# The tail of a decoder block: row sums, scaling and writes moved between engines

## The chip, the cores and the metric

The kernel runs on one core of one Trainium2 chip. The metric is device time in microseconds for one execution. Before the change three runs gave 615.2, 617.19 and 616.26 us, median 616.26. The engines are called TensorE (PE), VectorE (DVE), ScalarE (ACT), GpSimd (POOL) and SyncE (SP), with the profile's names in brackets.

## The reference, cut to what matters

One layer of a decoder over 512 tokens of 1024 columns: a mixer with three kinds of heads, then a mixture of experts with two of 32 experts per token, then a final norm. The change is in the last two steps: the sum of the experts' outputs with the residual, and the final norm.

```python
def reference(x, ...):
    for l in range(DEPTH):
        h = rms_norm(x, norm1_w[l])
        x = x + hybrid_mixer(h, w_in[l], ...)
        h = rms_norm(x, norm2_w[l])
        x = x + hier_moe(h, ...)          # top-2 experts of a group, weighted
    return rms_norm(x, final_norm_w)

def rms_norm(x, w):
    y = x * lax.rsqrt(jnp.mean(x * x, axis=-1, keepdims=True) + NORM_EPS)
    return y * w
```

## The kernel before, in words

Each engine has a program of its own, written out by hand; engines meet at semaphores, and an engine that waits holds up everything behind it in its program. The order of the code is the order of execution on each engine.

**Expert loop.** The 32 experts are worked off in 16 units of two experts (`unit(p, u)`). A unit gathers up to 64 tokens per expert, multiplies them by w1 and w3 (lines 1151 and 1166), forms the hidden rows on VectorE (line 2148), multiplies by w2 (line 1192), and leaves weighted rows in `oy` (line 2170). GpSimd scatters the rows of units 0 to 14 to the DRAM tensor `yd` (line 1645), which has two slots of 512 rows, one for each of a token's two experts. SyncE's queue streams the weights in (lines 636 to 646, 718 to 720).

**Tail.** The last unit's rows do not go through DRAM. Once the scatters have landed, SyncE reads `yd` back as four tiles `yt[t]` of 128 tokens, each [128, 2, 1024]: both slots of a token (line 732). For each tile the kernel adds slot 0, slot 1 and the last unit's contribution. That last part is a product of the one-hot matrix `selT` with `oy[1]` on TensorE, two PSUM banks of 512 columns per tile, `LAST[t]` (line 1204).

- For tiles 0 and 1 GpSimd adds slot 1 to slot 0 over all 1024 columns (line 1669), for tiles 2 and 3 TensorE adds slot 1 into the PSUM banks by a product with the identity (line 1210).
- VectorE adds the two PSUM banks to slot 0 (line 2220), which gives the sum of the tile.
- ScalarE squares the sum with a running total (line 1508) and takes the root (line 1510).
- VectorE's `finish(t)` takes the reciprocal `rf` (line 2205) and multiplies sum, `rf` and the final norm's weights in two halves of 512 columns into slot 1 (line 2209). It runs one tile behind the additions.
- SyncE writes each half to the output when it is there (line 737).

The final norm's weights are wanted as a row repeated on 128 partitions. TensorE makes it by eight small products (`norm_rows`, line 1127) into PSUM banks 1 and 2 (`FNB`). They stand at the head of unit 15, the last one.

Of the kernel before, what the change touches and what calls it, by code (L numbers as in the profile page):

```python
# [28 lines left out]
ACT = mybir.ActivationFunctionType  # L29
ALU = mybir.AluOpType  # L30
AX_X = mybir.AxisListType.X

P = 128
D = 1024
S = 512
T = S // P
KC = D // P
# [221 lines left out]
def build(nc, consts, x, n1w, w_in, foxb, convw, alog, dtb, gnw, w_out, n2w, rgw, rgb, rew, reb,  # L259
          ew1, ew3, ew2, fnw, out):  # L260
    KB = 1024
# [11 lines left out]
    with ExitStack() as ctx:  # L273
        def at(name, shape, offset, dt=F32):
            return nc.alloc_sbuf_tensor_at(name, shape, dt, offset=BASE + offset)

        def sem(name):
            return ctx.enter_context(nc.semaphore(name))
# [9 lines left out]
        tri, ident, strict = const("tri"), const("ident"), const("strict")  # L288
# [110 lines left out]
        pb = [ctx.enter_context(nc.psum_tensor(f"bank{i}", [P, 512], F32)) for i in range(8)]  # L399
# [22 lines left out]
        s_out = sem("s_out")  # L422
# [48 lines left out]
        W1_AT = [125 * KB, 93 * KB, 29 * KB, R3]  # L471
# [15 lines left out]
        oy = [at(f"oy{i}", [P, D], oy0 + 4 * i * KB) for i in range(2)]  # L487
# [17 lines left out]
        yt = [at(f"yt{i}", [P, 2, D], W1_AT[2] + 8 * KB * i) for i in range(T)]  # L505
        jk = at("jk", [P, D], W1_AT[0])
        selT = at("selT", [P, S], W1_AT[0] + 4 * KB)
        zt = at("zt", [P, D], R3 + 32 * KB)
        rv4 = lambda a, n, w: (rtA if n == 0 else rtB)[:, a:a + T * w].rearrange("p (t n) -> p t n", t=T)
        Wt, rank, oh1, oh2, LG = rv4(0, 0, NE), rv4(128, 0, NE), rv4(256, 0, NE), rv4(384, 0, NE), rv4(512, 0, NG + NE)  # L510
# [26 lines left out]
        xt_full = sem("xt_full"); xt_ready = sem("xt_ready"); up_full = sem("up_full"); gate_full = sem("gate_full"); sa_ready = sem("sa_ready"); loop_self = sem("loop_self"); next_rank = sem("next_rank"); pool_step = sem("pool_step")  # L537
        hid_ready = sem("hid_ready"); ht_full = sem("ht_full"); ht_ready = sem("ht_ready")
        oyA = sem("oyA"); oyB = sem("oyB"); scattered = [sem(f"scattered{i}") for i in range(2)]; s_fn = sem("s_fn")
        s_y = [sem(f"s_y{t}") for t in range(T)]  # L540
        s_zero = sem("s_zero"); zero_set = sem("zero_set"); gw_ready = sem("gw_ready"); tok_ready = sem("tok_ready"); rows_half = sem("rows_half"); first_half = sem("first_half"); w3_half = sem("w3_half"); fn_full = sem("fn_full"); w1_half = sem("w1_half"); w2_half = sem("w2_half"); down_half = sem("down_half")
        selt_full = sem("selt_full"); last_full = sem("last_full"); yy_done = sem("yy_done")
        FNB = (1, 2)
# [28 lines left out]
        def _(sp):  # L572
# [155 lines left out]
            sp.wait_ge(slots_freed, n * PAIRS + 1)  # L728
            sp.wait_ge(scattered[0], n * 128 + 16)
            sp.wait_ge(scattered[1], n * 128)  # L730
            for t in range(T):
                sp.dma_start(yt[t][:, :, :], yd.ap().rearrange("(k t p) d -> t p k d", k=2, p=P)[t]).then_inc(s_y[t], 16)
            for t in range(T):
                for i in range(2):
                    sp.wait_ge(fin_done, 2 * t + i + 1)
                    cs = slice(i * 512, (i + 1) * 512)
                    sp.dma_start(outv[t][:, cs], yt[t][:, 1, cs]).then_inc(s_out, 16)
            sp.wait_ge(s_out, 32 * T)

        @block.tensor  # L740
        def _(pe):
# [383 lines left out]
            def norm_rows(chunks):  # L1125
                for c in chunks:
                    m = pe.matmul(pb[FNB[c // HK]][:, (c % HK) * P:(c % HK + 1) * P],
                                  ident[0:KC, c:c + 1].broadcast_to([KC, P]), fnr[:, :], start=True, stop=True,
                                  skip_group_check=True)
                return m  # L1130

            def unit(p, u):
# [6 lines left out]
                if u == PAIRS - 1:  # L1139
                    pe.wait_ge(idx_ready, U + 2)  # L1140
                    for t in range(T):
                        m = pe.transpose(pb[0][:, t * P:(t + 1) * P], sel[:, t, :, :].rearrange("p a n -> p (a n)"), ident)
                    m.then_inc(selt_full, 1)
                    pe.wait_ge(s_fn, 16)
                    norm_rows(range(KC)).then_inc(fn_full, 1)
                pe.wait_ge(w1_full[u % 4], (p * 4 + u // 4) * 16 + 16)
                pe.wait_ge(sa_ready, U + 1)
                for c in range(KC):
# [49 lines left out]
            for t in range(T):  # L1198
                for i, b in enumerate(LAST[t]):
                    if t == 0:  # L1200
                        pe.wait_ge((oyA, oyB)[i], n * PAIRS + 1)
                    if t == T - 1 and i == 0:
                        pe.wait_ge(acc_done, 1)
                    m = pe.matmul(pb[b][:, :], selT[:, t * P:(t + 1) * P], oy[1][:, i * 512:(i + 1) * 512], start=True, stop=t < 2)
                if t < 2:
                    m.then_inc(last_full, 1)
            for t in (2, 3):
                pe.wait_ge(s_y[t], 16)
                for i, b in enumerate(LAST[t]):
                    m = pe.matmul(pb[b][:, :], ident, yt[t][:, 1, i * 512:(i + 1) * 512], start=False, stop=True)  # L1210
                m.then_inc(last_full, 1)

        def weight_high(e, g):
            e.wait_ge(raw_full[g % 3], 16 * (g // 3 + 1))
# [9 lines left out]
        def _(act):  # L1224
# [279 lines left out]
            passes(act, unit, lambda p: turned(p * PAIRS))  # L1504
            act.activation(PDT[0:1, 0:1], eps[0:1, :], ACT.Sqrt)
            for t in range(T):
                act.wait_ge(acc_done, t + 1)
                act.activation(jk[:, :], yt[t][:, 0, :], ACT.Square, accum_out=ssf[:, t:t + 1]).then_inc(ssf_done, 1)
                act.wait_ge(ssf_done, 2 * t + 1)
                act.activation(ssf[:, t:t + 1], ssf[:, t:t + 1], ACT.Sqrt, scale=1.0 / D, bias=eps).then_inc(ssf_done, 1)  # L1510

        @block.gpsimd
        def _(pool):
# [150 lines left out]
                gather(p * PAIRS + 2, 2)  # L1664

            n = passes(pool, unit, start)
            for t in (0, 1):
                pool.wait_ge(s_y[t], 16)
                pool.tensor_tensor(yt[t][:, 0, :], yt[t][:, 0, :], yt[t][:, 1, :], ALU.add).then_inc(yy_done, 1)

        @block.vector
        def _(dve):
            cnt = [0]

            def link(ins):
                cnt[0] += 1
                ins.then_inc(dve_self, 1)
                dve.wait_ge(dve_self, cnt[0])
# [519 lines left out]

            passes(dve, unit, start)

            dve.wait_ge(fn_full, 1)

            def finish(t):
                dve.wait_ge(ssf_done, 2 * t + 2)
                dve.reciprocal(rf[:, t:t + 1], ssf[:, t:t + 1]).then_inc(rf_done, 1)
                dve.wait_ge(rf_done, t + 1)
                for i, b in enumerate(FNB):
                    cs = slice(i * 512, (i + 1) * 512)
                    dve.scalar_tensor_tensor(out=yt[t][:, 1, cs], in0=yt[t][:, 0, cs], scalar=rf[:, t:t + 1], in1=pb[b][:, :],
                                             op0=ALU.mult, op1=ALU.mult).then_inc(fin_done, 1)  # L2210

            for t in range(T):
                if t < 2:
                    dve.wait_ge(yy_done, t + 1)
                else:
                    dve.wait_ge(s_y[t], 16)
                dve.wait_ge(last_full, t + 1)
                for i, b in enumerate(LAST[t]):
                    cs = slice(i * 512, (i + 1) * 512)
                    j = dve.tensor_tensor(yt[t][:, 0, cs], pb[b][:, :], yt[t][:, 0, cs], ALU.add)  # L2220
                j.then_inc(acc_done, 1)
                if t:
                    finish(t - 1)
            finish(T - 1)


_INS = ["x", "norm1_w", "w_in", "fox_forget_bias", "gdn_conv_w", "gdn_a_log", "gdn_dt_bias", "gdn_norm_w", "w_out",
# [30 lines left out]
```

## Time and profile before

| what | value |
|---|---|
| median of three runs | 616.26 us (615.2 to 617.19) |
| profiled execution | 615.13 us, span 613.2 us, granted clock 0.995 |
| busy over the span | PE 583.5 us (95%), DVE 239.4 (39%), ACT 199.2 (32%), POOL 182.7 (30%) |
| read-back of `yd` | 4 DMAs of 1024 KB, first issued at 589.71 us |
| output writes | 8 DMAs of 256 KB, 2.0 us each from issue to landing |
| idle time of VectorE before line 2220 | 4.4 us, both times until GpSimd's line 1669 |

Times in the rows are microseconds from the span's start unless marked ns. In a chain each piece is what the next one waited for. In a timeline a row gives start, duration, engine, line, operation, output and inputs, and in brackets how long the engine had idled and what ended it. `x2` stands for two instructions shown as one. TensorE is busy for 95% of the span, but its share says nothing about the tail, where the work goes round between four engines.

### The profile page before, as it was taken

To read this page: it belongs to the slowest core of one execution; us is meant where nothing else is said; L and a number is where in the kernel's file an instruction comes from. 1 tells how busy PE (TensorE), PEld (TensorE's weight loads), DVE (VectorE), ACT (ScalarE), POOL (GpSimd) and SP (SyncE) were. 2 spreads that over 40 slices of the span, in tenths; PEclk is the share of its full clock that TensorE was granted. 3 is DMA by queue.
4 is the path that set the end of the run, shared out by engine and by line. 5 is a ranking of instruction groups with operands and counts; after the bars stand their busy time and mean duration, and the time that the engine had idled before them with its cause. 6 is when DMAs were issued, how large, how long until landed. Compare 5 with 4: busy or idle time off the path is not lost.

```text
span 613.2 us, 12016 instructions
## 1 busy us (share of the span) xinstructions
PE 583.5 (95%) x4930; PEld 448.6 (73%) x4930; DVE 239.4 (39%) x588; ACT 199.2 (32%) x437; POOL 182.7 (30%) x126
## 2 busy tenths in 40 slices
PE   7999999999999999999999999999999999987994
PEld 4997887799998888866689998666566565654641
DVE  6235453582116712277542146323332232321116
ACT  7344545533323352534635321111111121111113
POOL 1433344173178423432363301111112111120011
PEclk9999999999999999999999999999999999999999
DMA  9665443421221122002698878999999999999986
GB/s 333 212 175 169 142 127 111 138 71 37 71 71 36 36 71 71 1 2 87 273 364 311 315 257 320 355 422 427 429 422 422 426 428 422 421 429 424 417 347 238
DMA packets 45001, 150.62 MB, mean 246 GB/s; under 512 B 8569, under 2 KB 29777, under 8 KB 38291
## 3 DMA queue, kind: packets, MB, share of 16 engines
q1 hardware_dynamic: 40352, 141.67, 61.0%
q0 software_dynamic: 4528, 8.15, 3.6%
q8 instruction: 40, 0.66, 0.4%
q14 instruction: 15, 0.11, 0.1%
q10 hardware_dynamic: 66, 0.03, 0.0%
HBM read 141.69 MB, written 16.27 MB: 258 GB/s over the span
## 4 chain that ended last, share of the span: by engine, by line
PE 68%; DMA 16%; DVE 9%; issue 3%; ACT 2%; POOL 1%; POOLq 0%; SPq 0%; DVEq 0%; ACTq 0%
PE bank L778 30%; PE bank L802 9%; DMA w<-in_expert_w_dram 7%; PE bank L1192 6%; DMA xg<-h2d,tok 5%; PE bank L1151 5%; PE bank L1166 5%; PE bank L1104 2%; PE bank L1090 2%; DVE Dm L1835 1%; DMA yd<-oy,dst 1%; PE bank L1084 1%; PE bank L1060 1%; DMA raw<-in_w_in_dram 1%; PE bank L909 1%
## 5 line engine op out<-in xcount | busy, mean ns | idle before, releaser
L1523 POOL TENSOR_TENSOR wlo<-raw,whi 128x1024 fp32r<-128x1024 f32 (+1 forms) x25 | 59.9, 2398 | 95.7 <-ACT whi L1221 95.7
L778 PE MATMUL bank<-wlo,hHi 128*128 128x256 f32 (+2 forms) x224 | 64.9, 290 | 0.0
L1645 POOL DMA_INDIRECT yd<-oy,dst x15 | 15.1, 1010 | 162.7 <-DVE oy L2170 162.7
L1151 PE MATMUL bank<-w,xT 128*64 128x256 f32 x512 | 59.9, 388 | 3.9 <-issue 3.9
L778 PE MATMUL bank<-whi,hHi 128*128 128x256 f32 (+1 forms) x208 | 59.9, 288 | 3.4 <-DVE cacc L1735 1.4
L1192 PE MATMUL bank<-w,hidT 128*64 128x512 f32 x256 | 58.5, 598 | 1.6 <-ACT hidT L1500 1.6
L1166 PE MATMUL bank<-w,xT 128*64 128x256 f32 x512 | 58.2, 380 | 1.8 <-DMA w<-in_expert_w_dram 1.8
L1151 PEld LDWEIGHTS bank<-w,xT 128*64 128x64 f32 x512 | 38.4, 140 | 28.5 <-issue 12.4
L778 PE MATMUL bank<-whi,hLo 128*128 128x256 f32 (+1 forms) x208 | 58.7, 282 | 0.0
L1166 PEld LDWEIGHTS bank<-w,xT 128*64 128x64 f32 x512 | 37.0, 137 | 20.2 <-DMA w<-in_expert_w_dram 2.7
L2148 DVE SCALAR_TENSOR_TENSOR hid<-bank,slot,sa 128x256 f32<-128x256 f32 x16 | 10.8, 677 | 95.0 <-issue 92.5
L778 PE MATMUL bank<-hHi,wlo 128*128 128x512 f32 x112 | 44.1, 393 | 0.0
L1221 ACT ACTIVATE whi<-raw 128x1024 fp32r<-128x1024 f32 (+1 forms) x25 | 26.6, 1062 | 52.1 <-PE bank L778 50.5
L1495 ACT ACTIVATE sa<-bank,slot 128x256 f32<-128x256 f32 x16 | 7.6, 474 | 108.8 <-PE bank L1151 108.8
L778 PEld LDWEIGHTS bank<-whi,hHi 128*128 128x128 f32 x208 | 39.2, 188 | 4.9 <-DVE cacc L1735 1.8
L778 PEld LDWEIGHTS bank<-wlo,hHi 128*128 128x128 f32 x224 | 42.2, 188 | 0.5
L778 PEld LDWEIGHTS bank<-whi,hLo 128*128 128x128 f32 x208 | 39.1, 188 | 0.0
L1192 PEld LDWEIGHTS bank<-w,hidT 128*64 128x64 f32 x256 | 17.2, 136 | 29.8 <-issue 27.2
L778 PE MATMUL bank<-hHi,whi 128*128 128x512 f32 x96 | 38.2, 398 | 0.0
L778 PE MATMUL bank<-hLo,whi 128*128 128x512 f32 x96 | 37.8, 394 | 0.0
L778 PE MATMUL bank<-whi_tight,hHi 128*128 128x256 f32 (+1 forms) x112 | 36.9, 330 | 0.5 <-issue 0.4
L1735 DVE SCALAR_TENSOR_TENSOR cacc<-bank,PCW,cacc 128x511 f32<-128x511 f32 (+2 forms) x36 | 26.4, 747 | 23.5 <-ACT cacc L1301 22.4
(377 smaller groups left out, 1122.8 us busy)
## 6 DMA issues: line engine op xcount, KB each, us to landing
w<-in_expert_w_dram SPq DMA_DIRECT2D x43, 2048.0 KB, 22.2
raw<-in_w_in_dram SPq DMA_DIRECT2D x24, 512.0 KB, 3.9
w<-in_expert_w_dram SPq DMA_DIRECT2D x10, 1024.0 KB, 8.5
yd<-zt SPq DMA_DIRECT2D x8, 512.0 KB, 5.2
yt<-yd SPq DMA_DIRECT2D x4, 1024.0 KB, 9.3
raw<-in_w_in_dram SPq DMA_DIRECT2D x6, 520.0 KB, 7.1
X<-in_x_dram SPq DMA_DIRECT2D x4, 512.0 KB, 5.8
raw<-in_w_out_dram SPq DMA_DIRECT2D x4, 512.0 KB, 3.4
```

The source lines that it names most:

```text
L778: m = pe.matmul(o, l, r, start=(at == 0 and c == 0 and i == 0), stop=(at == parts - 1 and kc == chunks[-1] and i == 2), skip_group_check=True)
L802: return pe.matmul(o, l, r, start=True, stop=True)
L1090: m = pe.matmul(pb[0][:, at + a:at + b], rows[:, t, :, :], TG[:, t, q:q + 1, a:b], start=(t == 0), stop=(t == T - 1), skip_group_check=True)
L1104: m = pe.transpose(pb[1 + c // 4][:, (c % 4) * P:(c % 4 + 1) * P], xg[s][:, c * P:(c + 1) * P], ident)
L1151: m = pe.matmul(pb[3][r, 0:FF], xT[:, c, r], w1[u % 4][:, e, c * FF:(c + 1) * FF], start=(c == 0), stop=(c == KC - 1), skip_group_check=True)
L1166: m = pe.matmul(pb[7][r, 0:FF], xT[:, c, r], w3[u % 4][:, e, c * FF:(c + 1) * FF], start=(c == 0), stop=(c == KC - 1), skip_group_check=True)
L1192: m = pe.matmul(pb[5 + n][r, :], hidT[:, c, r], w2[s][:, n, (2 * e + c) * 512:(2 * e + c + 1) * 512], start=(c == 0), stop=(c == 1), skip_ ...
L1221: e.activation(high_of(g), raw_of(g), ACT.Copy).then_inc(whi_done, 1)
L1523: pool.tensor_tensor(low_of(g), raw_of(g), high_of(g).bitcast(F32), ALU.subtract).then_inc(wlo_done, 1)
L1645: pool.indirect_dma_start(yd.ap()[:, :], bass.IndirectOffsetOnAxis(ap=dst_i[o][:, 0:1].bitcast(U32), axis=0), oy[o][:, :], None, bounds_ch ...
L1735: j = dve.scalar_tensor_tensor(out=a[:, s:S], in0=psum(name)[:, 0:S - s], scalar=PCW[:, 3 - s, blk:blk + 1], in1=a[:, s:S], op0=ALU.mult, ...
L2148: dve.scalar_tensor_tensor(out=hid[:, :, :].rearrange("q c p -> q p c"), in0=v(pb[7][:, 0:FF]), scalar=slot[:, u, 1:2], in1=v(sa[:, :]), o ...
```

## The change

- **TensorE**: `norm_rows` leaves unit 15 and follows tile 1's `selT` products in the tail. Tile 2 no longer gets its slot 1 from TensorE; for tile 3 each half is added as soon as its own read has landed.
- **SyncE**: tile 3 is read in two halves of 512 columns. Tile 1 is written as a whole, in one DMA, after tile 2 and ahead of tile 3.
- **GpSimd**: for tiles 0, 1 and 2 it adds columns 512 to 1023 of slot 1 to slot 0. Then it multiplies the sum of tile 1 by the norm row.
- **ScalarE**: after tile 0's root it copies the norm row from PSUM to a new SBUF tile `fnb`. After tile 3's root it multiplies tile 1's product by `rf` of tile 1.
- **VectorE**: for tiles 0, 1 and 2 it adds columns 0 to 511 of slot 1 to slot 0. It keeps the products of tiles 0, 2 and 3; of tile 1 it takes the reciprocal alone.

```diff
@@ tiles
+        fnb = at("fnb", [P, D], W1_AT[0] + 8 * KB)
@@ SyncE
-            for t in range(T):
-                sp.dma_start(yt[t][:, :, :], yd.ap().rearrange("(k t p) d -> t p k d", k=2, p=P)[t]).then_inc(s_y[t], 16)
-            for t in range(T):
+            rows = yd.ap().rearrange("(k t p) d -> t p k d", k=2, p=P)
+            for t in range(T - 1):
+                sp.dma_start(yt[t][:, :, :], rows[t]).then_inc(s_y[t], 16)
+            sp.dma_start(yt[T - 1][:, :, 0:512], rows[T - 1][:, :, 0:512]).then_inc(s_y[T - 1], 16)
+            sp.dma_start(yt[T - 1][:, :, 512:D], rows[T - 1][:, :, 512:D]).then_inc(s_last, 16)
+            for n, t in enumerate((0, 2, 3)):
+                if t == 3:
+                    sp.wait_ge(fin_act, 1)
+                    sp.dma_start(outv[1], yt[1][:, 1, :]).then_inc(s_out, 16)
                 for i in range(2):
-                    sp.wait_ge(fin_done, 2 * t + i + 1)
+                    sp.wait_ge(fin_done, 2 * n + i + 1)
                     cs = slice(i * 512, (i + 1) * 512)
                     sp.dma_start(outv[t][:, cs], yt[t][:, 1, cs]).then_inc(s_out, 16)
@@ TensorE, unit 15
-                    pe.wait_ge(s_fn, 16)
-                    norm_rows(range(KC)).then_inc(fn_full, 1)
@@ TensorE, tail
-                    m = pe.matmul(pb[b][:, :], selT[:, t * P:(t + 1) * P], oy[1][:, i * 512:(i + 1) * 512], start=True, stop=t < 2)
-                if t < 2:
+                    m = pe.matmul(pb[b][:, :], selT[:, t * P:(t + 1) * P], oy[1][:, i * 512:(i + 1) * 512], start=True, stop=t < T - 1)
+                if t < T - 1:
                     m.then_inc(last_full, 1)
-            for t in (2, 3):
-                pe.wait_ge(s_y[t], 16)
-                for i, b in enumerate(LAST[t]):
-                    m = pe.matmul(pb[b][:, :], ident, yt[t][:, 1, i * 512:(i + 1) * 512], start=False, stop=True)
-                m.then_inc(last_full, 1)
+                if t == 1:
+                    pe.wait_ge(s_fn, 16)
+                    norm_rows(range(KC)).then_inc(fn_full, 1)
+            for i, (b, landed) in enumerate(zip(LAST[T - 1], (s_y[T - 1], s_last))):
+                pe.wait_ge(landed, 16)
+                pe.matmul(pb[b][:, :], ident, yt[T - 1][:, 1, i * 512:(i + 1) * 512], start=False, stop=True).then_inc(last_full, 1)
@@ ScalarE
             for t in range(T):
-                act.wait_ge(acc_done, t + 1)
+                act.wait_ge(acc_done, t + 1 if t < T - 1 else T + 1)
                 act.activation(jk[:, :], yt[t][:, 0, :], ACT.Square, accum_out=ssf[:, t:t + 1]).then_inc(ssf_done, 1)
                 act.wait_ge(ssf_done, 2 * t + 1)
                 act.activation(ssf[:, t:t + 1], ssf[:, t:t + 1], ACT.Sqrt, scale=1.0 / D, bias=eps).then_inc(ssf_done, 1)
+                if t == 0:
+                    act.wait_ge(fn_full, 1)
+                    for i, b in enumerate(FNB):
+                        j = act.activation(fnb[:, i * 512:(i + 1) * 512], pb[b][:, :], ACT.Copy)
+                    j.then_inc(fnb_done, 1)
+            act.wait_ge(z_done, 1)
+            act.wait_ge(rf_done, 2)
+            act.activation(yt[1][:, 1, :], yt[1][:, 1, :], ACT.Copy, scale=rf[:, 1:2]).then_inc(fin_act, 1)
@@ GpSimd
-            for t in (0, 1):
+            for t in range(T - 1):
                 pool.wait_ge(s_y[t], 16)
-                pool.tensor_tensor(yt[t][:, 0, :], yt[t][:, 0, :], yt[t][:, 1, :], ALU.add).then_inc(yy_done, 1)
+                pool.tensor_tensor(yt[t][:, 0, 512:D], yt[t][:, 0, 512:D], yt[t][:, 1, 512:D], ALU.add).then_inc(yy_done, 1)
+            pool.wait_ge(fnb_done, 1)
+            pool.wait_ge(acc_done, 2)
+            pool.tensor_tensor(yt[1][:, 1, :], yt[1][:, 0, :], fnb[:, :], ALU.mult).then_inc(z_done, 1)
@@ VectorE
-            dve.wait_ge(fn_full, 1)
-            def finish(t):
+            def root(t):
                 dve.wait_ge(ssf_done, 2 * t + 2)
                 dve.reciprocal(rf[:, t:t + 1], ssf[:, t:t + 1]).then_inc(rf_done, 1)
+            def finish(t):
+                root(t)
                 dve.wait_ge(rf_done, t + 1)
...
-            for t in range(T):
-                if t < 2:
-                    dve.wait_ge(yy_done, t + 1)
-                else:
-                    dve.wait_ge(s_y[t], 16)
-                dve.wait_ge(last_full, t + 1)
-                for i, b in enumerate(LAST[t]):
-                    cs = slice(i * 512, (i + 1) * 512)
-                    j = dve.tensor_tensor(yt[t][:, 0, cs], pb[b][:, :], yt[t][:, 0, cs], ALU.add)
-                j.then_inc(acc_done, 1)
-                if t:
-                    finish(t - 1)
-            finish(T - 1)
+            def add_last(t, i):
+                cs = slice(i * 512, (i + 1) * 512)
+                return dve.tensor_tensor(yt[t][:, 0, cs], pb[LAST[t][i]][:, :], yt[t][:, 0, cs], ALU.add)
+            for t in range(T - 1):
+                dve.wait_ge(s_y[t], 16)
+                link(dve.tensor_tensor(yt[t][:, 0, 0:512], yt[t][:, 0, 0:512], yt[t][:, 1, 0:512], ALU.add))
+                dve.wait_ge(last_full, t + 1)
+                add_last(t, 0)
+                dve.wait_ge(yy_done, t + 1)
+                add_last(t, 1).then_inc(acc_done, 1)
+                if t == 1:
+                    dve.wait_ge(fnb_done, 1)
+                    finish(0)
+            root(1)
+            for i in range(2):
+                dve.wait_ge((s_y[T - 1], s_last)[i], 16)
+                dve.wait_ge(last_full, T + i)
+                add_last(T - 1, i).then_inc(acc_done, 1)
+            finish(2)
+            finish(3)
```

VectorE's program from the first addition of tile 1 to the additions of tile 2, before. `yt_189` to `yt_192` are tiles 0 to 3, `rtA` holds the roots and reciprocals, `bank` is a PSUM bank; behind each row stand the semaphores it waits for.

```order
L2220 TENSOR_TENSOR yt_190<-bank,yt_190 128x512 [waits last_full,yy_done]
L2220 TENSOR_TENSOR yt_190<-bank,yt_190 128x512
L2205 RECIPROCAL rtA<-rtA 128x1 [waits ssf_done]
L2209 SCALAR_TENSOR_TENSOR yt_189<-yt_189,rtA,bank 128x512 [waits rf_done]
L2209 SCALAR_TENSOR_TENSOR yt_189<-yt_189,rtA,bank 128x512
L2220 TENSOR_TENSOR yt_191<-bank,yt_191 128x512 [waits last_full,s_y2]
L2220 TENSOR_TENSOR yt_191<-bank,yt_191 128x512
L2205 RECIPROCAL rtA<-rtA 128x1 [waits ssf_done]
```

The same place now, with the line numbers of the changed kernel:

```order
L2237 TENSOR_TENSOR yt_190<-yt_190 128x512 [waits s_y1]
L2233 TENSOR_TENSOR yt_190<-bank,yt_190 128x512 [waits last_full,dve_self]
L2233 TENSOR_TENSOR yt_190<-bank,yt_190 128x512 [waits yy_done]
L2221 RECIPROCAL rtA<-rtA 128x1 [waits ssf_done,fnb_done]
L2228 SCALAR_TENSOR_TENSOR yt_189<-yt_189,rtA,bank 128x512 [waits rf_done]
L2228 SCALAR_TENSOR_TENSOR yt_189<-yt_189,rtA,bank 128x512
L2237 TENSOR_TENSOR yt_191<-yt_191 128x512 [waits s_y2]
L2233 TENSOR_TENSOR yt_191<-bank,yt_191 128x512 [waits last_full,dve_self]
L2233 TENSOR_TENSOR yt_191<-bank,yt_191 128x512 [waits yy_done]
L2221 RECIPROCAL rtA<-rtA 128x1 [waits ssf_done]
```

Each of tiles 1 and 2 has got an addition of its own ahead of the two PSUM additions, with both inputs in SBUF, and the second PSUM addition waits for GpSimd's half.

SyncE's program at the end, before (`out_dram` is the output):

```order
L732 DMA yt_191<-yd 128x2x1024
L732 DMA yt_192<-yd 128x2x1024
L737 DMA out_dram<-yt_189 128x512 [waits fin_done] x2
L737 DMA out_dram<-yt_190 128x512 [waits fin_done] x2
L737 DMA out_dram<-yt_191 128x512 [waits fin_done] x2
L737 DMA out_dram<-yt_192 128x512 [waits fin_done] x2
```

And now:

```order
L735 DMA yt_191<-yd 128x2x1024
L736 DMA yt_192<-yd 128x2x512
L737 DMA yt_192<-yd 128x2x512
L745 DMA out_dram<-yt_189 128x512 [waits fin_done] x2
L745 DMA out_dram<-yt_191 128x512 [waits fin_done] x2
L741 DMA out_dram<-yt_190 128x1024 [waits fin_act]
L745 DMA out_dram<-yt_192 128x512 [waits fin_done] x2
```

Tile 1's write has moved from second place to third, is one DMA of twice the size, and waits for ScalarE and not for VectorE.

## Rows read from the trace of the kernel before

**Rows 1.** Chain of waits in order of time, its last pieces (start, duration, what).

```profile
581.89 7.80 DMA yd<-oy,dst
589.71 5.20 DMA yt<-yd
595.00 2.33 POOL yt L1669
...
607.64 1.16 ACT jk L1508 x2
...
608.82 0.30 ACT rtA L1510
```

**Rows 2.** Read-backs of yd: all four, then the second, then the third alone.

```profile
L732 SPq DMA_DIRECT2D yt<-yd x4: 383/470/1078, 589.7 to 591.2; - x4
...
DMA to landing us min/median/max: 5.2/9.3/12.3
...
L732 SPq DMA_DIRECT2D yt<-yd x1: 470/470/470, 590.1 to 590.1; - x1
DMA to landing us min/median/max: 8.3/8.3/8.3
...
L732 SPq DMA_DIRECT2D yt<-yd x1: 470/470/470, 590.6 to 590.6; - x1
DMA to landing us min/median/max: 10.4/10.4/10.4
```

**Rows 3.** Timeline of the tail, VectorE.

```profile
600.90 1.29 DVE L2220 TENSOR_TENSOR yt<-bank,yt 128x512 f32<-128x512 f32 x2 [2.19 <-POOL yt L1669]
...
602.29 1.41 DVE L2209 SCALAR_TENSOR_TENSOR yt<-yt,rtA,bank 128x512 f32<-128x512 f32 x2
603.61 1.28 DVE L2220 TENSOR_TENSOR yt<-bank,yt 128x512 f32<-128x512 f32 x2
```

**Rows 4.** The same timeline, GpSimd.

```profile
598.51 2.35 POOL L1669 TENSOR_TENSOR yt<-yt 128x1024 f32<-128x1024 f32 x1 [1.18 <-DMA yt<-yd]
```

**Rows 5.** Groups of instructions by form (count, busy us, mean ns, idle before).

```profile
L2117 DVE TENSOR_TENSOR sel<-CT,rtA 128x512 f32<-128x512 f32 x8 | 5.4, 683 | 0.0
...
L1221 ACT ACTIVATE whi<-raw 128x1024 fp32r<-128x1024 f32 x19 | 20.1, 1059 | 41.2 <-PE bank L778 40.7 <-ACT rq L1269 0.2 <-ACT small L1269 0.2
...
L1498 ACT ACTIVATE selT<-bank 128x512 f32<-128x512 f32 x1 | 0.6, 591 | 0.0
```

**Rows 6.** GpSimd and VectorE at one time and apart: timeline, then groups, then line 1735.

```profile
132.00 2.88 POOL L1538 TENSOR_TENSOR qT<-qT,gb 128x512 f32<-128x512 f32 x2
132.33 1.41 DVE L1863 TENSOR_TENSOR Ym<-Nm,CT 64x256 f32<-64x256 f32 x1
...
210.33 0.42 DVE L1863 TENSOR_TENSOR Ym<-Nm,CT 64x256 f32<-64x256 f32 x1
...
L1550 POOL TENSOR_TENSOR Ym<-Dm,CT 128x512 f32<-128x512 f32 x4 | 4.4, 1094 | 9.7 <-ACT Dm L1341 9.7
...
L1735 DVE SCALAR_TENSOR_TENSOR cacc<-bank,PCW,cacc x36: 739/748/752, 51.3 to 115.3; 128x511 f32<-128x511 f32 x12, 128x510 f32<-128x510 f32 x12, 128x509 f32<-128x509 f32 x12
```

**Rows 7.** Output writes: the last one, then the stretch with two in flight (DMA share, GB/s last).

```profile
L737 SPq DMA_DIRECT2D out_dram<-yt x1: 333/333/333, 610.8 to 610.8; - x1
DMA to landing us min/median/max: 2.0/2.0/2.0
...
609.30:610.60 1.30, 0.00 (x0) 0.00 (x0) 1.26 (x3) 0.00 (x0) 0.00 (x0) 1.00 1.01 380
```

**Rows 8.** Unit 15: the norm row's products and what follows, then its w1 weights.

```profile
579.91 2.04 PE L1127 MATMUL bank<-fnr,CT 8*128 8x128 f32 x16
581.88 3.67 PE L1151 MATMUL bank<-w,xT 128*64 128x256 f32 x32
...
L636 SPq DMA_DIRECT2D w<-in_expert_w_dram x1: 434/434/434, 534.2 to 534.2; - x1
DMA to landing us min/median/max: 46.2/46.2/46.2
```

More of the change, by code:

```diff
@@ L539, in build @@
         oyA = sem("oyA"); oyB = sem("oyB"); scattered = [sem(f"scattered{i}") for i in range(2)]; s_fn = sem("s_fn")
+        s_last = sem("s_last"); fnb_done = sem("fnb_done"); z_done = sem("z_done"); fin_act = sem("fin_act")
         s_y = [sem(f"s_y{t}") for t in range(T)]
@@ L730, in _ @@
             sp.wait_ge(scattered[1], n * 128)
-            for t in range(T):
-                sp.dma_start(yt[t][:, :, :], yd.ap().rearrange("(k t p) d -> t p k d", k=2, p=P)[t]).then_inc(s_y[t], 16)
-            for t in range(T):
+            rows = yd.ap().rearrange("(k t p) d -> t p k d", k=2, p=P)
[7 more added lines that the diff above has]
+                    sp.dma_start(outv[1], yt[1][:, 1, :]).then_inc(s_out, 16)
                 for i in range(2):
-                    sp.wait_ge(fin_done, 2 * t + i + 1)
+                    sp.wait_ge(fin_done, 2 * n + i + 1)
                     cs = slice(i * 512, (i + 1) * 512)
                     sp.dma_start(outv[t][:, cs], yt[t][:, 1, cs]).then_inc(s_out, 16)
-            sp.wait_ge(s_out, 32 * T)
+            sp.wait_ge(s_out, 16 * 7)
         @block.tensor
```

## The prediction

> **What bounds the kernel now.** I read the chain of waits first, from its end. After the expert loop it is a chain of single events [rows 1]: the last scatter into yd lands at 589.7 us, tile 0 of yd has been read back at 594.9, GpSimd adds its two rows for 2.33 us, and near the end ScalarE squares the last tile at 607.64 and takes its root until 609.1, which VectorE's last products wait for. So the reader is to see three engines and one DMA queue passing four tiles along; no engine is full there.
>
> The read-backs pace the start [rows 2]. Tile 0 lands at 589.71 + 5.2 = 594.9, tile 1 at 590.1 + 8.3 = 598.4, tile 2 at 590.6 + 10.4 = 601.0, tile 3 at 591.2 + 12.3 = 603.5. I call these L0 to L3; the change leaves the first three alone, and the start of the reads hangs on the scatter, which it does not touch.
>
> VectorE's timeline [rows 3] gives its prices: a pair of PSUM additions 1.28 to 1.29 us, a pair of final products 1.41. It idled 2.19 us for GpSimd's addition of tile 1 and was then nearly continuous. ScalarE's root of a tile, from square to the end of Sqrt, is 607.64 to 609.12, 1.48 us [rows 1]. GpSimd's addition of 1024 columns is 2.35 us [rows 4].
>
> **The change part by part.** The sum is made against the profiled execution, 615.13 us with a span of 613.2; the median of the three runs is 616.26, so I add the difference to that.
>
> *Norm row's products moved.* The eight products left the head of unit 15, where they held TensorE 2.04 us [rows 8]. The weights behind them landed at 534.2 + 46.2 = 580.4, so the unit starts at 580.4 and not 581.88, about 1.5 us earlier. That is worth nothing: its output meets tile 0 of yd, which lands at L0 whatever TensorE does. The products now stand after tile 1's selection products, some 2 us there; cover is the wait for L1. fnb is then ready about 600.3: tile 0's sum ends about 597.6 (L0 + 2.65, worked out below for tile 1), its root 1.48 later, 599.1, plus two PSUM copies of 0.59 [rows 5]. If that cover were gone (unit 15 not earlier), fnb would come about 601.1, still before its first user.
>
> *Halves of the row sum.* GpSimd's 2.35 becomes about 1.09 for 512 columns [rows 6], beside a VectorE addition of 512 columns with both inputs in SBUF, 0.68 [rows 5]. Run side by side they would end L + 1.15. But the trace shows what such a pair does: a VectorE operation of 256 columns with two SBUF inputs takes 0.42 us alone and 1.41 beside GpSimd, and GpSimd's two 512-column products there took 1.44 each instead of 1.09 [rows 6]. VectorE's operations with one SBUF and one PSUM input show nothing of the kind: 36 of them, spread from 51 to 115 us where GpSimd works on and off, all lie between 739 and 752 ns [rows 6]. So I price the pair one after the other: 0.68 + 1.07 = 1.75 after landing.
>
> The Trainium skill, "SBUF — State Buffer", section "Who interferes with whom", says that a VectorE instruction with two SBUF inputs and a GpSimd instruction that reads SBUF share a port by an exclusive lock, and the second to issue waits out the whole of the first. By a mere sharing of bandwidth the sum below would end near +0.7, by the lock at +2.0. The rows go with the lock: sharing by halves would at most double 0.42 to 0.84, and 1.41 is more.
>
> Tile 1 then: VectorE first 598.48 to 599.16, its first PSUM addition to 599.85, GpSimd to 600.25, second addition to 601.0. GpSimd first makes it 601.6. Before it was 602.19: a gain of 0.6 to 1.2. Tile 0's finish, 1.6 us from its reciprocal on, ends 602.6 (603.2).
>
> *Tile 2's own addition.* Before, TensorE added tile 2's second row. Now GpSimd does its half from L2 = 601.1 to 602.2, and VectorE's half is queued behind tile 0's finish, at 602.6.
>
> *One tile's scaling off VectorE.* VectorE loses two products (1.41) and gets three additions in all (2.04). GpSimd gets the product of tile 1 with fnb, 1024 columns, two SBUF inputs, 2.35 us. It waits for tile 1's sum (601.0) and fnb (600.3), and stands behind tile 2's half: it starts at 602.2 and ends at 604.6. VectorE's addition of tile 2 comes at 602.6, 0.4 after it, and by the reading above sits until 604.6. Queued behind it on VectorE are all that is left: both PSUM additions of tile 2, tile 3's, and all last products; ScalarE waits for each. Bounds of this wait: 0 (no collision, or VectorE first) and 2.35 (arriving just behind); I take 2.0, from arrival to the product's end.
>
> Then: addition to 605.3, PSUM pair to 606.6; ScalarE's root of tile 2 606.65 to 608.1; tile 3's pair meanwhile to 608.05; root of tile 3 608.15 to 609.6. Before it ended at 609.1. **+0.5** so far.
>
> *Last tile in halves, and the new last write.* The halves of tile 3 land about 602.3 and 603.5, both long before 606.7: worth nothing while VectorE is late. (If its smaller rows made tile 3 land 0.5 us later, still nothing.) Tile 1's output, though, is now scaled by ScalarE after the root of tile 3: 609.6 + 1.06 [rows 5] + wake-up = 610.7. SyncE's queue puts that 512 KB write ahead of tile 3's two halves. Before, two writes of 256 KB were left at the end: the last was issued at 610.8 and landed 2.0 later, 612.8; a pair in flight moved at 380 GB/s [rows 7], 0.69 us each, so 1.3 of the 2.0 is fixed. Now 1.05 MB is left from 610.75 on: 610.75 + 1.3 + 2.76 = 614.8. Were the 512 KB free, the end would be 609.6 + 3.7 = 613.3 (3.7 is 612.8 less 609.1). Bounds of this term: 0 to 1.7; I take 1.5, because the wait for fin_act and VectorE's first half of tile 3 come within 0.1 us of each other and the bytes have to queue.
>
> Sum: +0.5 + 1.5 = **+2.0**, 617.1 for the profiled execution, 618.2 on the median.
>
> **Rivals.**
> - *VectorE reaches tile 2 before GpSimd's product starts.* Same port, but no long wait: tile 2's sums end at 604.75, root of tile 3 at 607.7, last landing 607.7 + 1.1 + 1.3 + 2.76 = 612.9: no change, 616.3. It decides at L2 − L1: GpSimd starts its product at L2 + 1.2, VectorE arrives at L1 + 4.25, so the gap has to exceed 3.1 us; it was 2.6 [rows 2]. Two other gaps (3.5 and 2.5) show that it moves.
> - *The halves run side by side.* For it: additions with a PSUM input overlap GpSimd unharmed. Against: the 1.41. No wait anywhere: sum of tile 1 at 600.4, tile 2 604.1, root of tile 3 607.05, last landing 612.2: −0.65, 615.6. This is the case on the other side; it decides at whether a 512-column addition beside GpSimd keeps near 0.68.
> - *The same without the write's price.* The 512 KB ride along beside tile 3's halves: 607.05 + 3.7 = 610.8, −2.0, 614.3. Against it the order of SyncE's queue and ScalarE's program, in which the scaling is last.
> - That the change does not do what it says: VectorE is relieved of 1.41 and loaded with 2.04, so the tile moved off it does not make it lighter. That is inside all cases.
>
> **How the numbers follow.** 0.3% of 616.26 is 1.85 us, about what a measurement of this kernel can tell from no change. Forecast 0.62: it lies just beyond that line, with some 0.8 us of doubt: slower 0.35, same 0.27. VectorE first 0.14: same 0.12, the rest 0.01 each way. Side by side 0.14: same 0.10, faster 0.04. Without the write's price 0.10: faster 0.09, same 0.01. Together faster 0.14, same 0.50, slower 0.36. The forecast's own range is 617.2 to 619.4; the range down to 615.2 takes in the next two cases, and 619.5 leaves room for the lock costing its full 2.35 and for the spread of the runs.
>
> **What would show it.** In the changed profile: unit 15's first products at 580.4; VectorE's half of the row sum, or GpSimd's, stretched to about 1.75 for tiles 0 and 1; VectorE's addition of tile 2 recorded at 2 to 2.7 us beside GpSimd's product; root of tile 3 ending near 609.6; tile 1's write issued about 0.1 us ahead of tile 3's first half, and about 4 us between it and the last landing. It is wrong if that addition takes 0.7 us, if the product starts after it, or if the last landing comes less than 3.9 us after tile 3's root.

## The result, and the profile after

| | before | after |
|---|---|---|
| median | 616.04 us (615.14 to 617.19, 14 runs) | 618.18 us (616.94 to 619.45, 14 runs) |
| ratio to before | | 1.0032, 95% interval 1.0024 to 1.0040 |
| profiled execution, span | 615.13, 613.2 us | 618.98, 616.7 us |
| GpSimd's addition of tile 1 to the end of the span | 14.7 us | 16.3 us |

The change makes the kernel 1.5 to 2.5 us slower. Of the 3.5 us between the two profiled spans 2.2 lie ahead of the read-back, which starts at 591.90 and not at 589.71; executions of one kernel differ by that much. So the tail is best measured from an event inside it. I use the start of GpSimd's addition of tile 1, which follows the landing of tile 1 by 0.1 us: 598.51 to 613.2 before [rows 4], 600.37 to 616.7 after. **The tail has grown by 1.64 us.** Of the kernel before there is one profile, so this figure has a spread of its own: counted from the start of the read-back the growth is 1.31 us (23.49 to 24.80), because tile 1 landed 8.7 us after that start before and 8.4 after.

The chain of waits of the changed kernel, its last pieces (start, duration, what), answers to [rows 1]:

```profile
583.96 7.92 DMA yd<-oy,dst
...
592.33 7.97 DMA yt<-yd
...
600.37 1.78 POOL yt L1684
...
604.38 2.67 DVE yt L2237
...
608.39 1.16 ACT jk L1515 x2
...
610.10 1.41 DVE yt L2228 x2
```

A new piece stands in it: VectorE's addition in SBUF (line 2237), 2.67 us, for tile 2. The timeline of the same stretch, with start and duration, shows why; it answers to [rows 3, 4, 6]:

```profile
600.32 0.69 DVE L2237 TENSOR_TENSOR yt<-yt 128x512 f32<-128x512 f32 x1 [1.05 <-DMA yt<-yd]
600.37 1.77 POOL L1684 TENSOR_TENSOR yt<-yt 128x512 f32<-128x512 f32 x1 [1.82 <-DMA yt<-yd]
...
602.18 0.69 DVE L2233 TENSOR_TENSOR yt<-bank,yt 128x512 f32<-128x512 f32 x1 [0.44 <-POOL yt L1684]
...
602.91 1.28 POOL L1684 TENSOR_TENSOR yt<-yt 128x512 f32<-128x512 f32 x1 [0.76 <-DVE yt L2233]
602.98 1.41 DVE L2228 SCALAR_TENSOR_TENSOR yt<-yt,rtA,bank 128x512 f32<-128x512 f32 x2
...
604.14 2.35 POOL L1687 TENSOR_TENSOR yt<-yt,fnb 128x1024 f32<-128x1024 f32 x1
604.30 2.74 DVE L2237 TENSOR_TENSOR yt<-yt 128x512 f32<-128x512 f32 x1
...
607.07 1.29 DVE L2233 TENSOR_TENSOR yt<-bank,yt 128x512 f32<-128x512 f32 x2
...
610.94 0.29 ACT L1517 ACTIVATE rtA<-rtA,CT 128x1 f32<-128x1 f32 x1
611.14 1.13 ACT L1525 ACTIVATE yt<-yt,rtA 128x1024 f32<-128x1024 f32 x1
```

On tile 1 both halves start within 0.05 us; VectorE's takes 0.69 and GpSimd's is stretched from 1.28 to 1.77. On tile 2 GpSimd's product of tile 1 began 0.16 us before VectorE's addition, and the addition is on record for 2.74 us: it ends 0.55 after the product does, a little less than its own length of 0.69. VectorE's products at 602.98, with one input in PSUM, run beside GpSimd at their usual 1.41.

The end of the span is the queue of writes: SyncE's issue of tile 1's write, then both writes of tile 3 (start of the issues, and least, middle and greatest time to landing; answers to [rows 7]):

```profile
L741 SPq DMA_DIRECT2D out_dram<-yt x1: 333/333/333, 612.3 to 612.3; - x1
DMA to landing us min/median/max: 2.7/2.7/2.7
...
L745 SPq DMA_DIRECT2D out_dram<-yt x2: 457/618/778, 612.7 to 613.2; - x2
DMA to landing us min/median/max: 3.0/3.1/3.1
```

The last landing is 613.2 + 3.1 = 616.3, so 4.0 us after tile 1's write was issued and 5.1 after tile 3's root at 611.23. Before, that last distance was 3.7.

### The profile page after: what moved, and what is told of

The parts are those of the page before. It is cut to its first block, busy times and chain, and to the rows that moved or that the text cites. A ratio compares the mean times of both kernels' runs of the same rounds, so it can differ in the third digit from the quotient of the medians.

```text
span 616.7 us, 12018 instructions
## 1 busy us (share of the span) xinstructions
PE 584.2 (95%) x4926; PEld 449.0 (73%) x4926; DVE 242.5 (39%) x589; ACT 201.4 (33%) x440; POOL 185.0 (30%) x128
## 4 chain that ended last, share of the span: by engine, by line
PE 65%; DMA 19%; DVE 8%; issue 3%; ACT 2%; POOL 1%; SPq 0%; DVEq 0%; POOLq 0%; ACTq 0%
PE bank L786 30%; PE bank L810 9%; DMA xg<-h2d,tok 8%; DMA w<-in_expert_w_dram 7%; PE bank L1198 5%; PE bank L1157 4%; PE bank L1172 3%; PE bank L1098 2%; PE bank L1112 2%; DMA yt<-yd 1%; DMA yd<-oy,dst 1%; DVE Dm L1853 1%; PE bank L1092 1%; DMA raw<-in_w_in_dram 1%; PE bank L1068 1%
```

## The experiments

Each ratio is to runs of the kernel before that were taken together with that run; their medians are 616.06, 616.23 and 616.17 us. "Tail" is the distance defined above: 14.7 before, 16.3 changed.

**The long addition taken away.** The changed kernel; GpSimd's product starts only when tile 2 is summed.

```diff
-            pool.wait_ge(acc_done, 2)
+            pool.wait_ge(acc_done, 3)
             pool.tensor_tensor(yt[1][:, 1, :], yt[1][:, 0, :], fnb[:, :], ALU.mult).then_inc(z_done, 1)
```

> The changed kernel, with one number changed: GpSimd's product of tile 1 with the norm row waits for tile 2's sum (acc_done 3) and not for tile 1's. Theory (the two engines shut each other out for whole instructions): VectorE's addition of tile 2 falls from 2.74 us to about 0.7, the root of tile 3 ends 1.8 to 2.0 us earlier after the read-back's start, and tile 1's write still stands last: 616.2 to 616.5, about as before the change. Rival (the long addition only takes up slack, or the loss lies ahead of the tail): addition 0.7 but time stays at 618.2. Rival (half of it is only shared bandwidth): 617.2.

Measured 615.90 us, ratio 0.9999 (0.9987 to 1.0012); tail 14.3 us. In its timeline the addition is short and the product comes later:

```profile
603.77 0.68 DVE L2237 TENSOR_TENSOR yt<-yt 128x512 f32<-128x512 f32 x1
...
605.76 1.27 DVE L2233 TENSOR_TENSOR yt<-bank,yt 128x512 f32<-128x512 f32 x2
...
605.92 2.36 POOL L1687 TENSOR_TENSOR yt<-yt,fnb 128x1024 f32<-128x1024 f32 x1 [2.25 <-DVE yt L2233]
```

The tail lost 2.07 us to nothing but the order of these two instructions, and the time all of the loss. The product now overlaps VectorE's additions that have an input in PSUM, and these keep 1.27 a pair. This theory holds, with a time 0.3 us under its range; shared bandwidth and slack fall. Since tile 1's write still stands late here, the rest of the change gains about what that write costs.

**The late write taken away.** The changed kernel, without tile 1's write; those rows of the output stay unwritten.

```diff
-                    sp.dma_start(outv[1], yt[1][:, 1, :]).then_inc(s_out, 16)
...
-            sp.wait_ge(s_out, 16 * 7)
+            sp.wait_ge(s_out, 16 * 6)
```

> The changed kernel without the 512 KB write of tile 1 (those 128 rows of the output are not written). Theory (the late write queues ahead of tile 3's halves): the last landing comes 1.3 to 1.5 us earlier, 616.7 to 616.9, with VectorE's long addition of 2.7 us as it was. Rival (the write rides along beside the others): no change, 618.2, and each of tile 3's halves lands 2.0 us after its issue either way.

Measured 616.52 us, ratio 1.0012 (1.0000 to 1.0023); tail 15.2 us, 1.1 shorter than the changed kernel's, with the addition of tile 2 still at 2.74. Tile 3's last write in this run:

```profile
L744 SPq DMA_DIRECT2D out_dram<-yt x1: 332/332/332, 610.8 to 610.8; - x1
DMA to landing us min/median/max: 2.1/2.1/2.1
```

It lands 2.1 us after its issue instead of 3.1. The write does queue ahead; its price is 1.1 by the tail and about 1.2 by the two ratios, so the time came out 0.2 us under the range of the theory.

**Norm row's products moved, alone.** The kernel before; only `norm_rows` goes behind tile 1's selection products, and VectorE's wait for it ahead of tile 0's finish.

```diff
-                    pe.wait_ge(s_fn, 16)
-                    norm_rows(range(KC)).then_inc(fn_full, 1)
...
+                if t == 1:
+                    pe.wait_ge(s_fn, 16)
+                    norm_rows(range(KC)).then_inc(fn_full, 1)
```

> The kernel before, with only the norm row's products moved behind tile 1's selection products. Theory: unit 15 starts about 1.5 us earlier against its weights, tile 0 of the read-back comes when it did, time the same as before within 0.3 us (616.0 plus or minus 0.3). Rival (the idle time this leaves on TensorE lowers its clock, or the products delay tile 2's sum by keeping TensorE until after its read-back has landed): 0.5 to 1 us slower.

Measured 616.72 us, ratio 1.0015 (1.0006 to 1.0025); tail 15.5 us. My theory was wrong and the rival's second half right, as TensorE and VectorE show:

```profile
602.83 3.60 PE L1211 MATMUL bank<-yt,CT 128*128 128x512 f32 x8
...
604.82 1.29 DVE L2219 TENSOR_TENSOR yt<-bank,yt 128x512 f32<-128x512 f32 x2 [0.74 <-PE bank L1211]
```

Two microseconds of small products push tile 3's selection products, and behind them the identity products of tile 2, past the landing of tile 2 (601.4); VectorE waits 0.74 us. The granted clock is 1.00 from 580 to 606 us, so the first half of the rival has nothing for it.

**The same products back, in the changed kernel.**

```diff
+                    pe.wait_ge(s_fn, 16)
+                    norm_rows(range(KC)).then_inc(fn_full, 1)
...
-                if t == 1:
-                    pe.wait_ge(s_fn, 16)
-                    norm_rows(range(KC)).then_inc(fn_full, 1)
```

> The changed kernel with the norm row's products put back at the head of unit 15. Alone in the kernel before, moving them cost 0.7 us, because TensorE then came late to tile 2's second row. Theory (in the changed kernel TensorE has no second row of tile 2, and VectorE's long addition ends later than anything TensorE does): same time as the changed kernel, 617.9 to 618.5. Rival (the move costs 0.7 here too): 617.5.

Measured 617.97 us, ratio 1.0028 (1.0016 to 1.0040); tail 16.4 us, addition of tile 2 2.73. The time alone does not settle it, since the rival's 617.5 lies inside the interval too. The tail and VectorE's program do: with the products back the tail is no shorter, and in neither placement does VectorE wait for TensorE at tile 2, which no longer needs identity products. So in the changed kernel the place of these products costs nothing that the profiles show.

**Halves alone.** The kernel before, with tiles 0 and 1 summed in halves.

```diff
-                pool.tensor_tensor(yt[t][:, 0, :], yt[t][:, 0, :], yt[t][:, 1, :], ALU.add).then_inc(yy_done, 1)
+                pool.tensor_tensor(yt[t][:, 0, 512:D], yt[t][:, 0, 512:D], yt[t][:, 1, 512:D], ALU.add).then_inc(yy_done, 1)
...
                 if t < 2:
+                    link(dve.tensor_tensor(yt[t][:, 0, 0:512], yt[t][:, 0, 0:512], yt[t][:, 1, 0:512], ALU.add))
...
+                    if t < 2 and i == 1:
+                        dve.wait_ge(yy_done, t + 1)
```

> The kernel before, with only tiles 0 and 1 summed in column halves on GpSimd and VectorE. Theory (one waits for the other, 1.75 us a pair and not 1.1): tile 1's sum ready about 0.5 us earlier after its landing, and of that little reaches the end, because tile 2's sum waits for TensorE's second row and VectorE then does two additions more: 615.5 to 616.0. Rival (halves truly in parallel): each half keeps 0.7 and 1.3 us, sum 1.1 us earlier, 615.0.

Measured 616.06 us, ratio 1.0001 (0.9989 to 1.0013), just above the theory's range and a microsecond above the rival's time. The timeline of tile 0, GpSimd first this time, because VectorE was still on unit 15's rows (594.12 to 594.87); and VectorE's additions of tile 2:

```profile
594.82 1.26 POOL L1669 TENSOR_TENSOR yt<-yt 128x512 f32<-128x512 f32 x1 [12.26 <-DMA yt<-yd]
594.83 1.79 DVE L2215 TENSOR_TENSOR yt<-yt 128x512 f32<-128x512 f32 x1
...
603.03 1.29 DVE L2221 TENSOR_TENSOR yt<-bank,yt 128x512 f32<-128x512 f32 x2 [1.03 <-PE bank L1210]
```

The halves run one after the other in either order, 1.8 us a pair. VectorE then waited 1.03 us for TensorE before tile 2, so what was gained on tile 1 did not reach the end. The tail is 15.2 us here at an unchanged time: tile 1 landed 0.95 us sooner after the read-back's start than before, and the rest of the tail did not follow. Where TensorE sets the pace, the tail by itself is thus no measure of the time.

**The changed kernel again**, for a second profile.

> The changed kernel once more, for a second profile of its tail. Theory: from GpSimd's addition of tile 1 to the end of the span 16.1 to 16.5 us, as in the first profile (16.3; before 14.7), with the addition of tile 2 again at 2.5 us or more. Rival (VectorE sometimes reaches tile 2 first): 14.5 us, addition 0.7.

618.53 us; tail 16.4 us, with the addition beside the product once more:

```profile
603.71 2.34 POOL L1687 TENSOR_TENSOR yt<-yt,fnb 128x1024 f32<-128x1024 f32 x1
...
603.86 2.74 DVE L2237 TENSOR_TENSOR yt<-yt 128x512 f32<-128x512 f32 x1
```

**A version with tile 1 early.** TensorE as before the change; tiles 0 and 1 in halves; product of tile 1 right after its sum, scaling after its root, write ahead of tile 2's.

```diff
...
+                if t == 1:
+                    act.wait_ge(z_done, 1)
+                    act.wait_ge(rf_done, 2)
+                    act.activation(yt[1][:, 1, :], yt[1][:, 1, :], ACT.Copy, scale=rf[:, 1:2]).then_inc(fin_act, 1)
...
+            for n, t in enumerate((0, 2, 3)):
+                if t == 2:
+                    sp.wait_ge(fin_act, 1)
+                    sp.dma_start(outv[1], yt[1][:, 1, :]).then_inc(s_out, 16)
```

> A version meant to beat both: TensorE's program as before the change (norm row's products in unit 15, tile 2's second row added by TensorE), row sums of tiles 0 and 1 in halves on two engines, tile 1's product on GpSimd right after its sum, its scaling on ScalarE right after its own root, its write ahead of tile 2's. No VectorE operation with two SBUF inputs is left once the product starts. Theory: product and VectorE do not meet, nothing large is left in the write queue at the end: 614.3 to 615.0, 1 to 1.7 us faster than before. Rival (ScalarE's scaling delays the roots by as much as VectorE saves): 615.8 to 616.3.

Measured 616.01 us, ratio 1.0000 (0.9989 to 1.0011), tail 14.0 us. The theory's time was missed and the rival's came out, but not for the rival's reason: VectorE waited for TensorE twice, and ScalarE's root of tile 2 for VectorE, not for the scaling, as the rows show. Whether the scaling would hold up that root once TensorE is in time is open.

```profile
604.64 1.29 DVE L2240 TENSOR_TENSOR yt<-bank,yt 128x512 f32<-128x512 f32 x2 [0.94 <-PE bank L1215]
...
605.96 1.06 ACT L1517 ACTIVATE jk<-yt 128x1024 f32<-128x1024 f32 x1 [0.28 <-DVE yt L2240]
606.61 1.29 DVE L2240 TENSOR_TENSOR yt<-bank,yt 128x512 f32<-128x512 f32 x2 [0.68 <-PE bank L1215]
```

**That version with the products in TensorE's gaps.** The norm row's products leave the head of unit 15 for the two places in it where TensorE waits.

```diff
...
+                if u == PAIRS - 1:
+                    pe.wait_ge(s_fn, 16)
+                    norm_rows(range(HK))
                 pe.wait_ge(hid_ready, U + 2)
...
+                if u == PAIRS - 1:
+                    norm_rows(range(HK, KC)).then_inc(fn_full, 1)
```

> The version with tile 1's early product, with one edit: the norm row's products stand in two places of unit 15 where TensorE waits, four ahead of the hidden rows' transposes and four behind them. Theory (that version stood still because TensorE came 0.94 us late to tile 2 and 0.68 late to tile 3): unit 15 ends 0.5 to 0.9 us earlier against the read-back, these two waits shrink by as much, 614.8 to 615.4, faster than before by 0.1 to 0.2%. Rival (TensorE's lateness only hid ScalarE's: the scaling ahead of the root of tile 2): 615.8 to 616.2, no change.

Measured 615.45 us, ratio 0.9989 (0.9978 to 0.9999); tail 15.0 us, a microsecond longer than the version before it. The time came within 0.05 us of the theory's range, but not by its mechanism: in the profile VectorE's two waits for TensorE grew from 1.62 to 1.99 us. These waits, and TensorE's own stretches (stretch, its length, busy share with the count of instructions, granted clock, DMA share, GB/s), which show why:

```profile
604.66 1.29 DVE L2243 TENSOR_TENSOR yt<-bank,yt 128x512 f32<-128x512 f32 x2 [1.56 <-PE bank L1218]
606.38 1.29 DVE L2243 TENSOR_TENSOR yt<-bank,yt 128x512 f32<-128x512 f32 x2 [0.43 <-PE bank L1218]
...
590.00:591.00 1.00, 1.00 (x8) 1.00 0.46 86
591.00:592.00 1.00, 1.00 (x6) 0.55 0.76 246
592.00:593.00 1.00, 1.00 (x4) 0.50 1.00 406
593.00:594.00 1.00, 1.00 (x6) 0.50 1.04 422
```

The clock fell to 0.50, the lower level of 1.2 GHz, inside unit 15's last products. They took 5.35 us there, where the version before it needed 3.65 at the same place.

**That kernel once more**, unchanged, to see whether the fall belongs to it.

> The version with the norm row's products in TensorE's gaps once more, for a second profile: in the first TensorE's granted clock was 0.50 from 592 to 594 us, in unit 15's last products (5.35 us and not 3.65). Theory (that drop was chance, and without it unit 15 ends earlier): clock 1.00 there, products 3.65 to 3.9 us, VectorE's waits for TensorE before tiles 2 and 3 down to 0.3 to 0.6 in all, tail 13.3 to 13.7 us. Rival (products with only 8 rows in front of them bring the drop about): again 0.50 for some 3 us and a tail of 15.

616.61 us in one execution, beside 615.91 for the kernel before; tail 14.7 us. The clock fell again at the same place, and chance, the theory here, is refuted, as TensorE's timeline and stretches show:

```profile
582.31 3.67 PE L1154 MATMUL bank<-w,xT 128*64 128x256 f32 x32 [0.65 <-DMA w<-in_expert_w_dram]
585.81 3.62 PE L1169 MATMUL bank<-w,xT 128*64 128x256 f32 x32
589.37 1.15 PE L1132 MATMUL bank<-fnr,CT 8*128 8x128 f32 x8
590.45 0.44 PE L1180 MATMUL bank<-CT,hid 128*128 128x128 f32 x2
590.82 1.15 PE L1132 MATMUL bank<-fnr,CT 8*128 8x128 f32 x8
591.90 5.35 PE L1200 MATMUL bank<-w,hidT 128*64 128x512 f32 x16
```

```profile
592.00:593.00 1.00, 1.00 (x6) 0.95 0.58 111
593.00:594.00 1.00, 1.00 (x4) 0.50 0.86 328
```

The version with tile 1 early at that place, with the gaps left empty:

```profile
591.12 0.44 PE L1179 MATMUL bank<-CT,hid 128*128 128x128 f32 x2 [0.82 <-DVE hid L2164]
...
592.03 3.65 PE L1197 MATMUL bank<-w,hidT 128*64 128x512 f32 x16 [0.47 <-ACT hidT L1505]
```

So the two gaps, 0.82 and 0.47 us, were not free to fill. With them filled TensorE does not idle from 582.31 to the fall, and the 1.7 us lost on the products is more than the 1.29 us that the gaps held. In all ten other profiles, that of the kernel before among them, the clock is 1.00 from 580 to 600 us. Two profiles of two tie the fall to this placement. A long stretch without idle does not bring it about by itself: the kernel before works without a pause from 575.74 to 589.01, the same small products among the rest, at 1.00 throughout. Whether the fall comes from the gaps missing at this place or from where the small products stand is not separated. Nor do the profiles say why the timed executions came out 0.1% below the kernel before all the same, a difference whose interval ends at 0.9999.

**Both losses taken away in the changed kernel.** ScalarE scales first, GpSimd multiplies by the norm row once VectorE's addition of tile 2 is done, and the write goes ahead of tile 2's.

```diff
...
+                if t == 1:
+                    act.wait_ge(rf_done, 2)
+                    act.activation(yt[1][:, 1, :], yt[1][:, 0, :], ACT.Copy, scale=rf[:, 1:2]).then_inc(fin_act, 1)
...
-            pool.wait_ge(acc_done, 2)
-            pool.tensor_tensor(yt[1][:, 1, :], yt[1][:, 0, :], fnb[:, :], ALU.mult).then_inc(z_done, 1)
+            pool.wait_ge(fin_act, 1)
+            pool.wait_ge(fnb_done, 2)
+            pool.tensor_tensor(yt[1][:, 1, :], yt[1][:, 1, :], fnb[:, :], ALU.mult).then_inc(z_done, 1)
...
+                if t == 2:
+                    j.then_inc(fnb_done, 1)
+                    dve.wait_ge(fnb_done, 2)
```

> A version of the changed kernel that takes both losses away: ScalarE scales tile 1's sum right after its root, before the norm row; GpSimd multiplies by the norm row afterwards, and only once VectorE's addition of tile 2 is done; tile 1's write stands ahead of tile 2's. Theory (the long addition cost 2.0 us and the late write 1.1 to 1.4, and they add): addition of tile 2 about 0.7, the last writes two of 256 KB with 2.0 us each, span's end 13.1 to 13.5 us after GpSimd's addition of tile 1 (before 14.7, changed kernel 16.3), 614.3 to 615.0, faster than before by 0.2 to 0.3%. Rival (ScalarE's scaling or VectorE's earlier reciprocal holds up tile 2's root): 15 us, no change from before.

Measured 615.20 us, ratio 0.9988 (0.9976 to 0.9999), tail 13.7 us. Faster than before, though barely clear of no change, and about 2.7 us faster than the changed kernel by the two ratios, but its tail is 0.2 to 0.6 us longer than the sum of both losses promised. What is left shows in its addition, its product and its last write:

```profile
602.93 0.67 DVE L2238 TENSOR_TENSOR yt<-yt 128x512 f32<-128x512 f32 x1
...
604.33 2.36 POOL L1688 TENSOR_TENSOR yt<-yt,fnb 128x1024 f32<-128x1024 f32 x1 [1.69 <-ACT yt L1525]
```

```profile
L745 SPq DMA_DIRECT2D out_dram<-yt x1: 333/333/333, 609.6 to 609.6; - x1
DMA to landing us min/median/max: 2.5/2.5/2.5
```

VectorE meets nothing. But the product ends at 606.69, so tile 1's write starts there, just ahead of four writes that follow within 3 us; 1.5 MB queue up and the last one lands after 2.5 us, not 2.0.

## Why the prediction was right

*The port.* Forecast: the addition of tile 2 comes 0.4 us behind the start of GpSimd's product and is recorded at 2 to 2.7 us. Measured: 0.16 behind, 2.74. The order, the start (602.2 after tile 1's landing at 598.4, so 3.8 later; measured 604.14 against 600.3, 3.8) and the price stand. Undoing this order alone gave back 2.07 of the tail and all of the time lost. Two engines that share by halves would have needed about 1.4, twice the 0.69. The exclusive lock that the Trainium skill states ("SBUF — State Buffer", section "Who interferes with whom") agrees with the 2.74.

*The halves.* Forecast 1.75 us a pair and not 1.1; measured 1.77 with VectorE first, 1.8 with GpSimd first. The rival with halves side by side is refuted by every profile here. The forecast's own two terms, 0.68 and 1.07, met the 1.77 partly by luck: a GpSimd addition of 512 columns takes 1.28 alone, not 1.07, and the pair (600.32 to 602.14) ends 0.15 us sooner than the two lengths alone add up to.

*VectorE first on tile 2* needed more than 3.1 us between two landings. In neither profile of the changed kernel did it occur: the two landings were 2.5 us apart, as the starts of GpSimd's halves show (600.37 and 602.91, 599.93 and 602.48), and the addition took 2.74 both times.

*The root of tile 3* was to end 0.5 us later; measured from tile 1's addition it is 10.86 against 10.61, +0.25. The change had gained nearly all that the long addition then cost: tile 1's sum was ready 2.50 us after its GpSimd addition began and not 3.68 (602.87 less 600.37, 602.19 less 598.51), 1.18 sooner, and VectorE no longer makes tile 1's two products, 1.41. That is 2.6 against the addition's 2.74.

*The late write* was the term mis-sized: 1.5 in the sum. Between tile 3's root and the last landing the profile shows +1.4, but leaving the write out gives back 1.1 only. Four microseconds from its issue to the end came out as forecast (4.06 and 4.0), though it was issued 0.4 us ahead of tile 3's first half and not 0.1. The remaining 0.3 is not the write's: in that run tile 3's root ends at 608.95, but VectorE is on tile 2's products until 609.2, and the last landing, 612.9, comes 3.95 after the root and not 3.7.

*Sum.* +2.0 forecast; +1.64 and +1.68 in the tail of two profiles, made up of 0.25 to tile 3's root, 1.1 for the write and 0.3 for VectorE on tile 2's products; +1.5 to +2.5 by the interval of the times. The mechanism was right, but that 618.2 met the median to 0.1 us is luck: the two halves of the sum were 0.25 and 0.4 too large, the 0.3 was not in it, and the base was 616.26 where more runs gave 616.04. The growth of the tail lies inside that interval; whether anything ahead of the tail is lost too is not shown.

*The norm row's products* were called worth nothing, covered by the wait for tile 1. Unit 15 did start when its weights had landed (536.6 + 46.0 = 582.6), 9.2 us ahead of the read-back and not 7.8:

```profile
582.71 3.67 PE L1157 MATMUL bank<-w,xT 128*64 128x256 f32 x32 [0.65 <-DMA w<-in_expert_w_dram]
```

And the move was free in the changed kernel by the tail (16.3 and 16.4 us, 16.4 with them back), but the step that gave the reason failed: the wait for tile 1 is no cover by itself. With tile 2's second row on TensorE the same move costs 0.66 us (0.4 to 1.5 by the interval), so the cover is that this row left TensorE. Two parts of the change that were priced apart belong together.

## What to carry to other kernels

Before splitting an elementwise sum over VectorE and GpSimd, look where each operand lies. Here VectorE's operations with an input in PSUM kept their length beside GpSimd (1.27 and 1.41 us a pair), with two inputs in SBUF the engines took turns for whole instructions, and a long GpSimd operation just ahead of a short VectorE one on the critical path cost nearly its full length (2.74 us for 0.69). Order them by a semaphore instead. Work moved off a busy engine also moves its output: see what then stands last in the write queue, since the last bytes, not the last arithmetic, ended this kernel.

## What the runs showed of the hardware

- Where both engines stood idle for the same landing, VectorE's record began 0.04 to 0.06 us ahead of GpSimd's, in all twelve such pairs of these profiles (0.69 and 1.77 us on tile 1). GpSimd went first where VectorE came from other work, as on tile 0 in the run with halves alone (1.26 and 1.79).
- A VectorE instruction that is shut out is recorded as running (2.74 us), not as waiting. In a table of waits it does not appear: the changed kernel's has 1.5 us for line 2237, the waits of tiles 0 and 1 for their landings. Only its duration beside the 0.68 of its like gives it away.
- ScalarE's scaling of 1024 columns took 1.13 to 1.15 us against 1.06 for the plain copy of [rows 5].
- With its two gaps in unit 15 filled by small products, TensorE's granted clock fell from 1.00 to 0.50 in that unit's last products, in both profiles of that version: 5.35 us for 16 matmul instructions instead of 3.65.
